# Constant products on TensorE ahead of the first inputs, and the order of work at the norms

## The diff under test

- GpSimd sets ones_d as its first work, before it waits for the last part of x and issues five loads.
- TensorE begins its program with 26 products of ones_d with itself (128x128, float32), as soon as ones_d is set; nobody reads the result.
- In front of layer norms 0 and 2 (the two behind a mixer) VectorE makes the last w_lo after tile 7 has been added, not before, and adds the squares of tile 6 to their sum after tile 7 has been added and shifted, not before.
- In all four layer norms TensorE makes the product of tile 7 for the mean before the product of the summed squares, not after it.
- In the last norm the 10 idle products ahead of the first sum go; 5 are made behind it.

```diff
--- before.py
+++ after.py
@@ -608,13 +608,13 @@
             return META if j == 0 else META + j * P
 
         def even_loads(pool):
+            nc.gpsimd.memset(ones_d[:], 1.0 / D).then_inc(forget_in, 1)
             pool.wait_ge(x_landed[3], 16)
             for dst, src in ((par[:], params), (ident[:], tables[:, 0:P]),
                              (alibi[:].rearrange("p h n -> p (h n)"), tables[:, TABLE["alibi"]:TABLE["alibi"] + 4 * T]),
                              (causal[:], tables[:, TABLE["causal"]:TABLE["causal"] + P]),
                              (lam_row[:].rearrange("p a n -> p (a n)"), lam_in)):
                 pool.dma_start(dst, src).then_inc(loaded, 16)
-            nc.gpsimd.memset(ones_d[:], 1.0 / D).then_inc(forget_in, 1)
             nc.gpsimd.memset(ones_h[:], 1.0 / P).then_inc(forget_in, 1)
             nc.gpsimd.memset(ones_g[:], 1.0 / 512).then_inc(forget_in, 1)
             nc.gpsimd.memset(f_row[:, 3, :], 1.0).then_inc(forget_in, 1)
@@ -1005,10 +1005,12 @@
 
             halves_before = halves_signalled(len(dense_step) - 1)
             for ck in range(4):
-                split_lo(dve, Step(FIRST_CHUNK["eo_b"] + ck + AHEAD))
+                if ck < 3:
+                    split_lo(dve, Step(FIRST_CHUNK["eo_b"] + ck + AHEAD))
                 for m in range(2):
                     ready = (chunk_done, FIRST_CHUNK["eo_b"] + ck + 1) if m else (half_done, halves_before + ck + 1)
                     ln00.tile_dve(dve, "eo_b", 2 * ck + m, 1.0, ready)
+            split_lo(dve, Step(FIRST_CHUNK["eo_b"] + 3 + AHEAD))
 
         MEANS = {26: 0, 27: 1, 30: 2, 31: 3, 32: 4}
 
@@ -1127,11 +1129,14 @@
 
             kg = KGROUPS.get(name, 1)
             for c in range(CHUNKS[name]):
-                if c >= split_before:
+                last = norm.sums_late and c == CHUNKS[name] - 1
+                if c >= split_before and not last:
                     split_lo(dve, Step(FIRST_CHUNK[name] + c + AHEAD))
                 if c % kg == kg - 1:
                     norm.tile_dve(dve, name, c // kg, factor, (chunk_done, FIRST_CHUNK[name] + c + 1),
                                   out=outs[c // kg] if c // kg < len(outs) else None)
+                if last:
+                    split_lo(dve, Step(FIRST_CHUNK[name] + c + AHEAD))
 
         def before_norm_act(act, name, norm, split_before=0):
 
@@ -1161,6 +1166,12 @@
 
             for _ in range(n):
                 nc.tensor.matmul(bank(b, P), ident[:], ident[:], start=True, stop=True, skip_group_check=True)
+
+        def early_products(pe, n):
+
+            pe.wait_ge(forget_in, 1)
+            for _ in range(n):
+                nc.tensor.matmul(bank(6, P), ones_d[:], ones_d[:], start=True, stop=True, skip_group_check=True)
 
         def load_logarithm():
 
@@ -1207,10 +1218,10 @@
 
             def pe(self, pe):
                 if self.summed:
-                    if self.last:
-                        idle_products(pe, 10, 6)
                     pe.wait_ge(sum_added, self.sums + KT - 1)
                     nc.tensor.matmul(flat[:, 3072:3072 + SEQ], ones_d[:], x_sum[:, META:T], start=True, stop=False, skip_group_check=True)
+                    if self.last:
+                        idle_products(pe, 5, 5)
                 for n, k in enumerate(self.squares):
                     pe.wait_ge(norm_squared, self.squares_before + n + 1)
                     last = nc.tensor.matmul(flat[:, 3072:3072 + SEQ], ones_d[:], self.sq[:, k, META:T],
@@ -1269,6 +1280,7 @@
                 self.mean_sq = at(name + "_mean_sq", [P, T])
                 self.rt = at(name + "_rt", [P, T])
                 self.n, self.nl = norms["all"], norms["layer"]
+                self.sums_late = self.nl in (0, 2)
                 norms["all"] += 1
                 norms["layer"] += 1
                 self.hi_before = KT * split
@@ -1295,17 +1307,17 @@
                 pe.wait_ge(sum_added, self.sums + KT - 2)
                 pe.wait_ge(ln_copied, 3 * self.nl + 1)
                 self.sums_pe(2048, ones_d, self.rest, True, False)
+                tiles_out(pe, self.tile)
+                self.sums_pe(2048, ones_d, x32[:, KT - 1], False, True).then_inc(ln_means, 1)
                 pe.wait_ge(ln_summed, self.summed_before() + KT - 2)
                 self.sums_pe(3072, ones_d, self.sq_sum, True, False)
-                tiles_out(pe, self.tile)
-                self.sums_pe(2048, ones_d, x32[:, KT - 1], False, True).then_inc(ln_means, 1)
                 pe.wait_ge(ln_squared, KT * (self.nl + 1))
                 self.sums_pe(3072, ones_d, self.sq[:, (KT - 1) % 3], False, True).then_inc(norm_var, 1)
                 idle_products(pe, 27 if self.wide else 26)
 
             def tile_dve(self, dve, name, k, factor, ready, out=None):
                 u = FIRST_TILE[name] + k
-                if k > SHIFT_TILES:
+                if k > SHIFT_TILES and not (k == KT - 1 and self.sums_late):
                     self.squares_sum(dve, {5: range(2, 4), 6: range(4, 6), 7: range(6, 7)}[k])
                 dve.wait_ge(*ready)
                 o = halves(x32[:, k], self.wide)
@@ -1330,6 +1342,8 @@
                     nc.vector.tensor_tensor(self.xc[:, j, c], x32[:, j, c], self.shift[:, c], ALU.subtract).then_inc(ln_less, 1)
                 if k == SHIFT_TILES:
                     self.squares_sum(dve, range(1, 2))
+                if k == KT - 1 and self.sums_late:
+                    self.squares_sum(dve, range(6, 7))
 
             def squares_sum(self, dve, tiles):
                 c = slice(self.c0, T)
@@ -3522,6 +3536,7 @@
 
         @block.tensor
         def _(pe):
+            early_products(pe, 26)
             first_group_pe(pe)
             even_attention_pe(pe)
             even_out_pe(pe)
```

## What the kernel has to compute

```python
def _layer_norm(x, g, b):
    xf = x.astype(F32)
    mu = jnp.mean(xf, axis=-1, keepdims=True)
    var = jnp.mean(jnp.square(xf - mu), axis=-1, keepdims=True)
    y = (xf - mu) * lax.rsqrt(var + LN_EPS)
    return (y * g.astype(F32) + b.astype(F32)).astype(x.dtype)
...
    for layer in range(DEPTH):
...
        h = _layer_norm(DEEPNORM_ALPHA * h + mix, ln_g[layer, 0], ln_b[layer, 0])
        h = _layer_norm(DEEPNORM_ALPHA * h + _sq_relu_mlp(h, ffn_w1[layer], ffn_w2[layer]),
                        ln_g[layer, 1], ln_b[layer, 1])
...
def rmsnorm(x, g):
    x32 = x.astype(jnp.float32)
    y = x32 * lax.rsqrt(jnp.mean(x32 * x32, axis=-1, keepdims=True) + EPS)
    return (y * g.astype(jnp.float32)).astype(x.dtype)
```

## The kernel as it stood

| what | value |
| --- | --- |
| median of 3 runs | 2673.89 us (2673.74 to 2673.92) |
| the profiled execution's own time | 2673.44 us |
| its span | 2671.6 us, granted TensorE clock 0.998 |
| PE busy | 2617.3 us (98%) |
| DVE busy | 1675.3 us (63%) |
| ACT busy | 1267.8 us (47%) |
| POOL busy | 183.2 us (7%) |
| chain that ended last | PE 85%, DVE 8%, ACT 4%, issue 2%, DMA 1% |

### Its profile

One profiled execution on the slowest core, in us unless ns is written; L12 is line 12 of the kernel. 1 busy time (PEld: TensorE's weight loads), 2 busy tenths in 40 slices (PEclk: granted clock), 3 DMA queues, 4 the chain that ended last, 5 costly groups with the idle time before them and its releaser, 6 DMA issues.

```text
span 2671.6 us, 42472 instructions
## 1 busy us (share of the span) xinstructions
PE 2617.3 (98%) x16495; PEld 2237.1 (84%) x16495; DVE 1675.3 (63%) x2902; ACT 1267.8 (47%) x2049; POOL 183.2 (7%) x234
## 2 busy tenths in 40 slices
PE   8999999999999999999999999999999999999998
PEld 7877789999998798779898786766877777799996
DVE  4544586265565465487265535875589986696784
ACT  4556465153364354356154434254464554475561
POOL 1111000000000000000000012051000000000000
PEclk9999999999999999999999999999999999999999
DMA  9994836958646564736557979922433333254451
GB/s 357 219 229 104 218 88 224 218 167 245 142 159 216 145 188 138 236 105 192 148 163 246 260 182 266 256 58 79 144 95 119 113 112 115 79 189 148 156 171 55
DMA packets 187722, 450.56 MB, mean 169 GB/s; under 512 B 14984, under 2 KB 31368, under 8 KB 186896
## 3 DMA queue, kind: packets, MB, share of 16 engines
q1 hardware_dynamic: 108368, 264.29, 29.3%
q0 software_dynamic: 60000, 167.78, 26.6%
q10 hardware_dynamic: 19168, 15.93, 2.1%
HBM read 438.24 MB, written 159.51 MB: 224 GB/s over the span
## 4 chain that ended last, share of the span: by engine, by line
PE 85%; DVE 8%; ACT 4%; issue 2%; DMA 1%; POOL 0%; DVEq 0%; ACTq 0%; POOLq 0%
PE ps L399 30%; PE ps L1531 25%; PE ps L549 6%; PE ps L3328 4%; PE ps L2339 2%; PE ps L1976 2%; PE ps L2130 2%; PE ps L2014 2%; PE ps L2876 2%; PE ps L791 2%; PE ps L919 1%; DVE w_lo L370 1%; ACT w_hi L362 1%; PE ps L878 1%; DVE xs L3029 1%
## 5 line engine op out<-in xcount | busy, mean ns | idle before, releaser
L370 DVE TENSOR_TENSOR w_lo<-raw,w_hi 128x1024 fp32r<-128x1024 f32 x500 | 611.0, 1222 | 472.7 <-ACT w_hi L362 471.6
L362 ACT ACTIVATE w_hi<-raw 128x1024 fp32r<-128x1024 f32 x500 | 527.0, 1055 | 517.5 <-PE ps L399 296.5
L1531 PE MATMUL ps<-x_hi,w_hi 128*128 128x264 f32 (+1 forms) x1120 | 317.4, 283 | 2.2 <-DVE rg L1910 0.7
L1531 PE MATMUL ps<-x_hi,w_lo 128*128 128x264 f32 (+1 forms) x1120 | 316.4, 282 | 0.0
L1531 PE MATMUL ps<-x_lo,w_hi 128*128 128x264 f32 (+1 forms) x1120 | 316.1, 282 | 0.0
L399 PE MATMUL ps<-x_hi,w_hi 128*128 128x512 f32 (+1 forms) x688 | 249.4, 380 | 16.1 <-DVE w_lo L370 9.4
L399 PE MATMUL ps<-x_lo,w_hi 128*128 128x512 f32 (+1 forms) x688 | 245.2, 374 | 0.0
L399 PE MATMUL ps<-x_hi,w_lo 128*128 128x512 f32 (+1 forms) x688 | 244.0, 372 | 0.0
L1531 PEld LDWEIGHTS ps<-x_hi,w_hi 128*128 128x128 f32 x1120 | 210.8, 188 | 5.1 <-issue 2.2
L1531 PEld LDWEIGHTS ps<-x_hi,w_lo 128*128 128x128 f32 x1120 | 211.1, 188 | 0.0
L1531 PEld LDWEIGHTS ps<-x_lo,w_hi 128*128 128x128 f32 x1120 | 210.6, 188 | 0.4
(11 more groups left out here) (501 smaller groups left out, 5823.9 us busy)
## 6 DMA issues: line engine op xcount, KB each, us to landing
raw<-in_weights SPq DMA_DIRECT2D x255, 512.0 KB
raw<-weight_sums SPq DMA_DIRECT2D x280, 256.0 KB
weight_sums<-in_weights POOLq DMA_DIRECT2D x36, 1536.0 KB, 20.2
raw<-in_weights SPq DMA_DIRECT2D x210, 256.0 KB
weight_sums<-in_weights POOLq DMA_DIRECT2D x12, 2048.0 KB, 31.3
weight_sums<-in_weights POOLq DMA_DIRECT2D x12, 1792.0 KB, 22.1
weight_sums<-weight_sums POOLq DMA_DIRECT2D x12, 1536.0 KB, 14.7
weight_sums<-weight_sums POOLq DMA_DIRECT2D x4, 2048.0 KB, 21.1
```

The costliest lines, as they stand in the source:

```text
L362: nc.scalar.activation(w_hi[:, s], raw[:, s], ACT.Copy).then_inc(hi_ready, 1)
L370: nc.vector.tensor_tensor(w_lo[:, s], raw[:, s], w_hi[:, s], ALU.subtract).then_inc(lo_ready, 1)
L1531: last = nc.tensor.matmul(out_, w[:, s, 4 * (b % 2) + k], a, start=kind in "125" and k == n == 0, stop=k == 3 and n == 2, skip_group_check ...
```

## A guess before measuring

TensorE, busy 98% of the span, was taken to bound the kernel. Gains of 2.2 + 2.0 + 1.3 + 1.1 = 6.6 us, taken as 6.3, gave 2667.6 us, range 2665.3 to 2670.3.

## On the chip

New time over old: 0.9967, so close to no change.

| what | before | after |
| --- | --- | --- |
| median, 8 runs each | 2673.72 us (2672.36 to 2673.92) | 2665.30 us (2663.47 to 2670.07) |
| ratio | | 0.9967, 95% interval 0.9959 to 0.9976 |
| profiled execution, its span | 2673.44 us, 2671.6 us | 2663.89 us, 2662.1 us |

The change takes 8.4 us off the median. The profiled pair differs by 9.55 us (2673.44 - 2663.89). The page of the changed kernel: the head, and busy time by engine.

The account below looks back on a forecast made before the run.

Parts of the forecast that it names:

- the start: Ahead of the first input product: 26 early products give back 2.3 us and overrun about 0.1, so 2.2 us net.
- The step that failed: Second and fourth layer norms: only TensorE's order changes, which hides under ScalarE's table load, so 0 us.
- The first norm: First layer norm: last tile added about 3 us earlier, logarithm moves from 356.36 to about 354.4, 2.0 us.
- The third norm: Third layer norm: same order as the first with narrower tiles, 1.3 us, an estimate.
- The end: Last norm: ten fillers ahead of the first sum hold the logarithm; five of them behind the sum free 1.1 us.
- The sum: Whole kernel: 2.2 + 2.0 + 1.3 + 1.1 = 6.6 us, taken as 6.3.
- The 0.3 us taken off for later waits: Whole kernel: some of the 6.6 us may be lost to later waits, so 6.3 was taken.
- The strongest way to slower: Early products all at half clock to 13 us, first group 3.6 us late, norms giving nothing: about 2676.5 us; slower 0.02.

## Looking back

### Why the prediction was wrong

The measured 2665.3 us lie at the very bottom of the range of 2665.3 to 2670.3 us, 2.3 us under the forecast of 2667.6: the direction was right, and the gain was set too low, 6.3 us for the 8.4 measured (2673.72 before, 2665.30 after).

**The main cause of the outcome** is shown: the four layer norms became 5.1 us shorter, because the mean no longer waits for a late tile and for the sum of squares. With the two orders of work at the norms (VectorE's and TensorE's) changed alone, the kernel took 2668.39 us for 2673.54, ratio 0.9982 (0.9972 to 0.9991). In the profiled pair the start brings 2.3 us more and the last norm 1.1 us; the start was also run alone, the last norm was not.

**The step that failed** is "in the second and fourth only TensorE's order changes, which hides under ScalarE's table load: 0". It measured 0.87 us in the second layer norm and 0.61 in the fourth. With TensorE's order changed alone, the second took 5.24 us from its first sum to its logarithm, for 6.11, and the fourth 4.84, for 5.46. The step took the sum of squares for work done while TensorE waits for the last tile. But TensorE comes to the sums only when its last product is issued (718.92 us in the kernel before), VectorE has added the last tile at 719.81, when the first sum ends, and so the sum of squares stood between a finished tile and the mean. The table load does not hide that, it follows it: ScalarE loads the table after it has copied the mean and squared it (722.97 to 723.61, the load from 723.63), so the load moves with the mean; in the changed kernel it starts at 716.33, which is 3.64 us behind the first sum and no longer 4.71. For that load the Trainium skill ("ScalarE: Activation LUTs", What ACT_TABLE_LOAD costs) has 1283 ns, and the rows here have 1.28 us.

**The first norm** was forecast at 2.0 us and measured 2.46. The description was right, that the last tile comes sooner and the sums on TensorE then decide; the tile came 4.1 us sooner, not about 3 (it is added 2.35 us behind the first idle product, before 6.45), and the mean then hangs on those idle products and two sums (344.91 to 347.14), not four. What the forecast does not say is that this needs both orders: VectorE's alone brought 1.58 us, TensorE's alone 0.24. **The third norm**, 1.3 us by estimate, measured 1.12.

**The start** was forecast at 2.2 us and measured 2.30: attention's first product at 27.94 us, before 30.24. That it came so close is in part luck: in the six traces of kernels without the 26 early products the slow start cost 1.5 to 2.5 us, and the forecast was read from one of them. An early product did cost 0.46 us at half and 0.23 at full clock, and the 26 ended where the first real product began. With nothing but the early products taken out of the changed kernel it took 2667.17 us, and attention began at 30.0 again. By the Trainium skill ("TensorE: Matmul & The Clock Gate", What's actually happening) the array starts at 1.2 GHz, activity brings 2.4, and the point of transition differs by some 0.5 us between runs. The traces agree in kind and scatter more: from the first product it took 3.0 to 5.8 us.

**The end** was forecast at 1.1 us and measured 1.11.

**The sum.** The parts make 8.47 us for the 6.6 added up: of the 1.87 us missing, 1.48 are the second and fourth norm, 0.46 the first and 0.1 the start, less 0.2 at the third. The 0.3 us taken off for later waits had no row behind them: the profiled pair did lose 0.38 us between the fourth norm and the last, but the kernels scatter by as much there whatever was edited. That the parts come within 0.1 us of the 8.4 between the medians is closer than the scatter of both kernels warrants (2672.4 to 2673.9 us before, 2663.5 to 2670.1 after). Part of that scatter is a half-clock stretch near 150 us, which cost the profiled execution of before 1.45 us and the changed one nothing.

**The strongest way to slower**, that all early products run at half clock to 13 us, did not come about: by the pace of the products some 30 of the 52 passes ran at full clock, and the last ended at 9.5 us.

### What to carry to other kernels

Where a chain ends in several sums on one in-order engine, put first the one whose result the longest tail hangs on, and do so together with the order that makes its last input early: here the two together gave 5.1 us and one by one 3.7. A product of a constant costs nothing while TensorE has nothing to do, but it must not end long before the real work: here 26 such products, up to the first real one, brought 2.3 us, and 12 that ended 4 us before it brought none. A row that seems to hide another hides nothing if it starts from that other's result; ask what a table load waits for before calling something hidden under it.

### What the runs showed of the hardware

- The clock's fall and rise are not at a fixed distance from the work. The grant fell 2.0 us after the last early product where there were twelve, and 3.1 us (before) and 4.3 us (after) behind the last product of the kernel. From the first product on, it took 3.0 us until the fast pace with twelve early products and 4.8 and 5.2 us in the two kernels with 26 (the start alone, and the changed kernel). In five traces without early products it took 3.6 to 5.8 us, that is eight to thirteen slow pairs.
- The same lull in the same place may or may not cost the clock. At 150 to 155 us the granted clock was 0.66 in the kernel before, 0.66 without the early products, 0.66 with twelve early products, 0.72 with VectorE's order alone, 0.74 with both orders, and 1.00 with TensorE's order alone, with the start alone and in the changed kernel, though no edit touches that stretch. With TensorE's order alone TensorE was busy 0.59 and 0.57 of the two us from 148 to 150, just as in the kernel before, and the clock stayed. Both kernels that start with 26 products were spared in their one profile each, and one of six others; two cases do not show a rule.
- The granted clock in the rows reads 1.00 at the start of the kernel before, while the pairs follow each other at half pace (0.44 us for 0.245) until some 14.5 us. With twelve early products, whose clock rose and fell once, the same rows read 0.50 from 8 us on. At the head of a trace the pace of the products tells the clock, and the column does not.
